# The gate projections z of a hybrid decoder layer, spread over all turns of the scan

**Profile.** The page is one execution under the profiler, slowest core; times in us unless marked ns, Lnnn a source line. Parts: engine busy times, 40 slices in busy tenths (PEclk is TensorE's granted clock), DMA queues, the critical chain, the costliest instruction groups (busy, mean ns, idle before and its releaser), DMA issues.

```text
span 3854.9 us, 67271 instructions; the slowest of 8 cores (3809.2 to 3854.9 us)
## 1 busy us (share of the span) xinstructions
PE 2713.4 (70%) x20061; PEld 1818.1 (47%) x20274; DVE 2176.8 (56%) x4895; ACT 1631.3 (42%) x4025; POOL 349.7 (9%) x624
## 2 busy tenths in 40 slices
PE   3575787877787778878777778787878787664313
PEld 2243454545455555545454545454546464341213
DVE  5173474747474747474656666565756574430444
ACT  3251444545453536353535353545454544421200
POOL 1000000000000000001010001000000000114200
PEclk8787898989898989988898899898989898785556
DMA  7777435353535352626262535353534444379556
GB/s 163 168 179 190 178 138 194 136 190 133 190 130 196 120 201 102 219 72 238 106 217 103 205 127 198 134 192 140 192 136 170 144 152 174 80 232 159 104 174 208
DMA packets 205238, 624.90 MB, mean 162 GB/s; under 512 B 45796, under 2 KB 124772, under 8 KB 142600
## 3 DMA queue, kind: packets, MB, share of 16 engines
q0 software_dynamic: 104832, 520.93, 42.5%
q1 hardware_dynamic: 100056, 99.64, 8.2%
HBM read 593.20 MB, written 71.44 MB: 172 GB/s over the span
## 4 chain that ended last, share of the span: by engine, by line
PE 38%; DMA 29%; issue 12%; DVE 11%; ACT 7%; POOL 1%; DVEq 1%; SPq 0%; ACTq 0%; POOLq 0%
PE bank L560 15%; DMA wbuf<-wbf 13%; DMA wbf<-wbuf 7%; PE bank L779 4%; DMA sss<-gT 3%; PE bank L789 3%; PE bank L616 2%; DVE acc L1222 2%; PE bank L675 1%; PE bank L664 1%; DMA wbuf<-wall 1%; DMA sss<-qT 1%; PE bank L715 1%; ACT Eb L1029 1%; PE bank L717 1%
## 5 line engine op out<-in xcount | busy, mean ns | idle before, releaser
L560 PE MATMUL bank<-hT,wbuf 128*128 128x256 bf16 (+2 forms) x7888 | 1074.6, 289 | 212.2 <-DVE t L1232 102.1
L560 PEld LDWEIGHTS bank<-hT,wbuf 128*128 128x128 bf16 x7888 | 779.7, 104 | 436.3 <-issue 286.3
L1222 DVE SCALAR_TENSOR_TENSOR acc<-bank,prm_sb,acc 128x256 f32<-128x256 f32 x1152 | 548.3, 482 | 228.0 <-ACT acc L919 141.3
L1460 POOL DMA_DIRECT2D wbuf<-wbf x432 | 229.0, 530 | 3127.9 <-PE bank L560 2388.2
L919 ACT ACTIVATE acc<-bank,prm_sb 128x256 f32<-128x256 f32 x384 | 175.8, 466 | 491.5 <-PE bank L560 491.4
L779 PE MATMUL bank<-ynT,wbuf 128*128 128x256 bf16 (+1 forms) x2176 | 276.3, 285 | 80.4 <-DMA wbuf<-wbf 64.1
L616 PE MATMUL bank<-wbuf,hT 128*128 128x512 bf16 x1036 | 267.8, 412 | 90.1 <-DMA wbuf<-wbf 58.3
L935 ACT ACTIVATE xbcT<-acc,prm_sb 128x256 bf16<-128x256 f32 (+1 forms) x408 | 201.2, 497 | 181.7 <-DVE acc L1222 181.1
L779 PEld LDWEIGHTS bank<-ynT,wbuf 128*128 128x128 bf16 x2176 | 216.4, 103 | 125.6 <-issue 89.4
L1232 DVE SCALAR_TENSOR_TENSOR t<-bank,prm_sb,rope_sb 128x256 f32<-128x256 f32 x160 | 75.5, 479 | 340.6 <-ACT qsq L952 340.5
L1060 ACT ACTIVATE gT<-bank 128x256 bf16<-128x256 f32 (+1 forms) x272 | 99.4, 372 | 340.1 <-DMA sss<-gT 192.9
(11 more groups left out here) (213 smaller groups left out, 4598.9 us busy)
## 6 DMA issues: line engine op xcount, KB each, us to landing
wbuf<-wbf POOLq DMA_DIRECT2D x432, 1024.0 KB, 7.1
xin<-xp SPq DMA_DIRECT2D x64, 512.0 KB, 11.9
wbuf<-wall POOLq DMA_DIRECT2D x27, 1024.0 KB, 10.3
wbf<-wbuf POOLq DMA_DIRECT2D x27, 1024.0 KB, 12.2
yp<-sttr SPq DMA_DIRECT2D x64, 256.0 KB
gT<-sssm SPq DMA_DIRECT2D x22, 512.0 KB, 4.5
sss<-gT SPq DMA_DIRECT2D x22, 512.0 KB, 5.5
qT<-sssm SPq DMA_DIRECT2D x10, 512.0 KB, 4.6
```

Source lines behind the costliest of these rows:

```text
L560: i = T.matmul(bk[:, 0:n], lhsT=wbuf[ws][:, kc, cj * 128:(cj + 1) * 128], rhs=src[:, kc, 0:n], start=(kc == 0), stop=(kc == 7))
L1222: V.scalar_tensor_tensor(out=a, in0=src, scalar=w, in1=a, op0=ALU.mult, op1=ALU.add).then_inc(s_taps, 1)
L1460: G.dma_start(out=wbuf[w][:], in_=wbf[g] if t else wall[g]).then_inc(ld_w[w], 16)
```

**Starting point.**

- time, median of 3 runs (lowest, highest): 3865.23 us (3862.4 to 3871.82)
- the profiled execution's own time, and its span: 3856.06 us, 3854.9 us
- TensorE matmul busy: 2713.4 us, 70%
- VectorE busy: 2176.8 us, 56%
- ScalarE busy: 1631.3 us, 42%
- granted TensorE clock, mean of the slowest core: 0.856
- HBM traffic: 172 GB/s over the span

**Computes.**

```
h = rms_norm(x)
q, k, v, z_a, z_s, xbc, dt, g = split(h @ w_in)
o_a = window_attention(rope(norm(q)), rope(norm(k)), v)   # window 128, with sinks
xs, B, C = split(silu(causal_conv(xbc)))
y = ssd_scan(xs, softplus(dt), A, B, C) + D * xs          # chunks of 128 tokens
o_s = group_rms_norm(y * silu(z_s))
p_a = (o_a * silu(z_a)) @ w_attn_proj
p_s = o_s @ w_ssd_proj
out = x + (sigmoid(g_a) * p_a + sigmoid(g_s) * p_s) @ w_out
```

**Modification.** The 16 turns of z are put at the head of the list over which the scan is spread. The scan's 62 turns are spread over all 83 turns of that list, in place of 4 over 16 and 58 over 67. The sample tile keeps its order.

```diff
         if t != SMP:
             scan = ssd_turns(t)
-            out += spread(z_turns(t), scan[:4])
             gates = gate_turns(t)
             norms = spread_turns(rms_turns(t + 1), gates[0:4])
-            f = qk_turns(t) + spread_turns(attn_turns(t), norms + gates[4:8]) + spread_turns(dt_turns(t + 1), gates[8:16])
-            out += spread(f, scan[4:])
+            f = z_turns(t) + qk_turns(t) + spread_turns(attn_turns(t), norms + gates[4:8]) + spread_turns(dt_turns(t + 1), gates[8:16])
+            out += spread(f, scan)
             out.append(('gtanh', t, 0))
```

**Outcome.** The kernel now needs 0.82% more time.

The changed kernel takes 3895.53 us against 3866.34 us of the kernel before on the same chips (medians of 6 runs each), 29 us more: ratio 1.0082, 95% interval 1.0044 to 1.0119. It is slower, by a small and measurable amount. The forecast was 3807 us. Medians are of all runs, slow ones among them; ratios and their intervals are of the fast runs alone, whose mean for the kernel before was 3866 us here and 3857 us and 3852 us beside the experiments.

What follows compares the result with a forecast made beforehand. It took the z stage as TensorE-bound, with idle TensorE time in the later stretches. Per tile 4.0 + 1.5 - 1.9 = 3.6 us, 58 us for sixteen, took 3865 to about 3807 us, range 3745 to 3875 us.

Steps and rivals of the forecast that it cites:

- The stage of z's projections is bound by TensorE and can take scan turns.: In the z (gate) stage, TensorE is busy 24.1 of 28.0 us, so scan turns 4 to 11 can run there.
- Idle time goes with the scan turns that move: In q, k, attention and gate turns, 50 scan turns instead of 58 remove 8/58 of 29.2 us idle, 4.0 us per tile.
- The strongest way to the other side: Table loads delay bank evictions TensorE awaits, half of 123 us on the path, q/k waits unchanged: about 3926 us; slower 0.19.
- Six table loads more per tile: In the z stage, Exps between Silus add 7.7 us of ScalarE per tile, a quarter, 1.9 us, on the path.
- DMA waits, 1.5 us per tile less: In the z stage, six weight groups are asked for less densely, saving 1.5 us of 2.7 and 1.1 us waits.

**Why the prediction was wrong.**

The main cause of the measured outcome: the change does win what it was to win in the stage of q and k (39.9 to 33.9 us per tile), and the attention stage gives it back (48.6 to 54.1 us per tile). The new spacing moved the scan's `y` turns, each 17 matmuls and then three VectorE steps of 0.7 us, from between the attention's last scores and the sums that need them to a place ahead of those scores. There their VectorE steps hold up the masking of the scores, and their matmuls no longer fill TensorE's wait for it. In two of a tile's four pairs of sums TensorE now waits 3.7 and 3.4 us; over the span its wait for the masked scores went from 24.8 to 115.9 us. With these two pairs put behind the next `y` turn, and all else of the change as it is, the kernel takes 3739.6 us, 149 us less; on the kernel before the same move wins 18 us. With the attention's order of before put back and z still spread it takes 3812.3 us. The added table loads are the second, smaller cause: without them, with z copied and its Silu left out, the kernel takes 3853.5 us, 36 us less than the changed one.

Point by point:

- *The stage of z's projections is bound by TensorE and can take scan turns.* Right. Eight more turns of the scan cost z 1.7 us per tile with the added table loads and next to nothing without them (30.8 us against 31.1 on the slowest cores, 30.7 against 30.0 as the mean of all), at a granted clock of 1.00 and TensorE busy 30.2 of 33.0 us in the tile looked at.
- *Idle time goes with the scan turns that move: 8/58 of TensorE's 29.2 us behind z, 4.0 us per tile.* This is the step that failed. Idle time was treated as a property of turns, spread evenly, but it belongs to particular pairs: a step of TensorE and the chain through ScalarE and VectorE that must end ahead of it. In one tile TensorE's idle time in q/k, attention and gates went from 29.1 to 31.2 us (29.0 to 31.3 as the mean over tiles 3 to 16), and did not fall by 4.0. Thinning the scan shortened q/k by 6.0 us per tile, more than the whole term, and the attention lost 5.5, a term with the other sign that the sum did not have. With z spread but the attention's order of before, the kernel ran 1.2% faster than before (3812.3 us, ratio 0.9879). The reverse is as steep: with z as before and the attention's order of the change, q/k held five scan turns more than before and took 8.6 us more per tile.
- *The strongest way to the other side.* It named ScalarE delaying evictions for TensorE, and unchanged waits for q and k. The waits for VectorE's first step on q and k did fall, from 181 to 150 us over the span; the way that came true, new waits further down the list, was not named.
- *Six table loads more per tile, 7.7 us of ScalarE, a quarter of it on the path, 1.9 us.* The count was right, 96 in all at 1.28 us each. The price measured was 2.2 us per tile: the mechanism right, the size short by 0.3 us per tile, 5 us in all. (Of the 28 us of z that were read for it, ScalarE is busy 11.3, not about 12.)
- *DMA waits, 1.5 us per tile less.* The direction was right, the size too large: in one tile z waited 2.7 us for weights after, against 3.8 before, and as the mean over tiles 3 to 16 it was 2.3 against 3.3.

The stages' sum closes: q/k -6.0, z +1.7, attention +5.5, gates +0.4, convolution +0.2 make 1.8 us per tile, some 29 us for sixteen, and 29 us were measured.

The Trainium skill, page "ScalarE: Activation LUTs", section "What ACT_TABLE_LOAD costs", gives about 1283 ns for a load and about 1380 ns more for a drain, some 2.66 us for each switch to another set of functions. The trace agrees on the load, 1283 ns, and not on the drain: in this stretch of the changed kernel the Silu of z_s ends at 1210.85 us, and the Exp begins at 1212.17 us.

```profile
1210.25 0.60 ACT L908 ACTIVATE zs<-bank 128x512 bf16<-128x512 f32 x1 [1.02 <-PE bank L615]
1210.88 1.28 ACT L1028 ACT_TABLE_LOAD   x1
1212.17 1.09 ACT L1028 ACTIVATE Eb<-bank 128x512 bf16<-128x512 f32 x2
```

A switch costs 1.32 us here, from the end of one function to the start of the next, and 1.33 us as the median of the 131 loads that have an instruction on either side. The measurement decides: in this case a load costs ScalarE little more than the 1.28 us that the prediction's sum took for it.

**What to carry to other kernels.**

When work is interleaved by a ratio, a change of the ratio moves every pair of neighbours, also in stages that the change doesn't seem to touch. Before pricing such a change, write out the two orders and look, for each step that waits on a chain through other engines, at what independent matmuls stand between the chain's start and the step, and at what other work stands ahead of the chain in the queues of the engines that it goes through. An average of idle time per turn hides these pairs, and a result near zero may be a large win and a large loss: time the stages apart.

**What the runs showed of the hardware.**

A wait can cost TensorE more than its length. In the changed kernel half of the sums of the attention's exponentials stand behind waits of 3.7 and 3.4 us. These rows are the stretch ahead of the second pair's wait, the wait, and the sums behind it (core 2; busy us of each engine, granted clock, DMA share, GB/s):

```profile
1275.00:1281.00 6.00, 5.14 (x39) 2.45 (x36) 3.31 (x7) 1.72 (x3) 0.00 (x0) 1.00 0.00 0
1281.00:1285.70 4.70, 0.43 (x2) 0.09 (x1) 2.19 (x5) 3.90 (x11) 0.00 (x0) 0.81 0.05 6
1285.70:1289.00 3.30, 3.03 (x7) 1.17 (x9) 2.05 (x4) 1.71 (x5) 0.00 (x0) 0.50 0.42 155
```

TensorE is busy 5.14 of 6.00 us at the full clock, 2.4 GHz, then 0.43 of 4.70 us, and the sums get the granted clock 0.50, 1.2 GHz: the pair's first four matmuls take 1.86 us together. With this pair and the fourth put behind the next `y` turn, the same four take 1.03 us at a granted clock of 1.00, though TensorE had stood still for 3.03 us shortly before, up to 1428.61 us:

```profile
1429.90:1432.00 2.10, 2.10 (x18) 0.85 (x13) 1.57 (x3) 1.93 (x5) 0.00 (x0) 1.00 0.00 0
```

Moving the two pairs, with waits of 7.2 us per tile, won 9.3 us per tile, and the mean granted clock of the slowest core rose from 0.852 to 0.870; how much of the win is the clock's was not measured apart.

The Trainium skill, page "TensorE: Matmul & The Clock Gate", section "Part 1: The HAM clock gate (the "warmup" mystery)", has TensorE's clock at 1.2 GHz when it has been idle and at 2.4 GHz when it has been busy. The trace agrees on the two levels: 1.00 ahead of the wait, 0.50 behind it.
